# Attention value products issued in two batches a step instead of four

## The chip, the cores and the metric

The program runs on one core of one Trainium2 chip. The metric is the device time of one execution in microseconds (us); lower is better. All arithmetic of the attention is in float32.

## The reference, cut to what matters

The program computes one inference step of a two-layer decoder trunk: a convolution layer and then a sparse-attention layer, for 512 prompt tokens and 8 sequences of 4 sample tokens. Only the prompt attention matters here. For every query and head there are three branches, each with its own softmax and its own gate:

```
p_c = masked_softmax(q·kc*scale - slope*dist)   # compressed keys
p_s = masked_softmax(q·k_sel*scale - slope*dist)   # selected blocks
p_w = masked_softmax(q·kw*scale - slope*dist)   # window
o = g0 * (p_c @ vc) + g1 * (p_s @ v_sel) + g2 * (p_w @ vw)
```

With 512 prompt tokens, blocks of 64 and 16 selected blocks, the selection takes every block, and the window of 512 covers every earlier key. Both large branches are then plain causal attention over 512 keys, each with its own keys and values (branch 0 and branch 1 below). The compressed branch has 31 keys and its weights are ready before the loop.

## The kernel before, in words

Every engine has an instruction stream of its own, written out by hand, and waits for the others through counting semaphores. The prompt attention is a loop of 8 steps `i` (line 899 for TensorE). A step treats two heads (`r` is 0 or 1), both branches `b` and all four query tiles `t` of 128 queries: 16 units `u`. Function `unit` (line 84) gives their order: units 0 to 3 are branch 0 with the early tiles t = 0, 1 of both heads, units 4 to 7 are branch 0 with the late tiles t = 2, 3, units 8 to 11 branch 1 early, units 12 to 15 branch 1 late. Tile t sees (t+1)·128 keys, so the early units have widths 128, 256, 128, 256 and the late ones 384, 512, 384, 512.

One unit goes through the engines like this:

- TensorE, `qk(i, u)` (lines 850 to 866): scores into PSUM bank u mod 4, in two matmuls (high and low part of the keys). It waits until the score of unit u-4 has been read (`sc_ready`, line 863).
- VectorE, `score(i, u)` (line 1593): adds the bias and finds the maximum. It waits for `qk_done` (line 1587).
- ScalarE, `exp(i, u)` (line 1258): exponential and row sum.
- VectorE, `invert(i, u)` (L1599) and `normalize(i, u)` (L1608): reciprocal of the sum, weights times reciprocal times gate.
- TensorE, `transpose(i, u)` (L874): t+1 transposes into PSUM bank 4 or 5. It waits for the normalised weights and until the copy of unit u-2 has freed the bank (`pt_kept`, line 872).
- ScalarE, `copy_weights(i, u)` (L1272): the transposed weights to SBUF, into `PTA` (early tiles, one buffer per branch) or `PTB` (late tiles, one buffer for both branches).
- TensorE, `pv(i, m)` (lines 877 to 897): the value products of four units 4m to 4m+3. m = 0 is branch 0 early, 1 branch 0 late, 2 branch 1 early, 3 branch 1 late. `pv(i, 0)` begins with the compressed branch (L888). All four add into one bank, 6 + i mod 2. An early batch has 8 matmuls of width 256, a late one 16 (L895); as float32 each leaves two records, so the trace shows x16 and x32. A batch waits for `pt_kept` of its last unit.

The streams are offset against each other. In turn u TensorE issues `qk(u)`, `transpose(u-5)` and sometimes a batch; ScalarE `copy_weights(u-5)`, then `exp(u)` (lines 1276 to 1281); VectorE `score(u)`, `normalize(u-2)`, `invert(u-1)`, and in turn 8 `gate_heads(i-1)` (L1620), which reads the finished bank of the step before (lines 1622 to 1636). For u below 5 the transposes and copies are those of units 11 to 15 of the step before. TensorE's batches stand behind the transpose of turns 2, 6, 10 and 14: `pv(i-1, 2)`, `pv(i-1, 3)`, `pv(i, 0)`, `pv(i, 1)`.

Four other waits hang on `pv_done`: ScalarE's copies of units 4 and 12 (`PTB` free, lines 1265 to 1268), its copies of units 0 and 8 (`PTA` free, line 1270), VectorE's `gate_heads`, and GpSimd's `compressed(i)` (line 1897), which copies the compressed weights of the next step into `PT` once `pv(i-1, 0)` has read them. GpSimd then makes the two bias tables of the step (`distance`, L1891), the first when unit 13 of the step before has been scored, the second when unit 15 has been. Step 0 makes its tables earlier. GpSimd's query preparation (L1878, L1882) runs one step ahead.

Of the kernel before, what the change touches and what calls it, by code (L numbers as in the profile page):

```python
# [95 lines left out]
def build(nc, io):  # L96
    ctx = ExitStack()
    with ctx:
# [460 lines left out]
        def _(pe):  # L559
# [290 lines left out]
            def qk(i, u, gp):  # L850
                r, b, t = unit(u)
                n = (t + 1) * P
                q = QS[i % 2][r][:, t * P:(t + 1) * P]
                if u < 4 and u % 2 == 0:
                    pe.wait_ge(ql_set, 2 * i + r + 1)
                if u == 0 and i == 0:
                    pe.wait_ge(kl_ready, 4)
                elif u == 8 and i == 0:
                    pe.wait_ge(kl1_ready, 4)
                elif u == 8 and i == 4:  # L860
                    pe.wait_ge(kl1_last, 4)
                if u >= 4 or i >= 1:
                    pe.wait_ge(sc_ready, 16 * i + u - 3)

                nc.tensor.matmul(ps[:, u % 4, 0:n], q, KS[b][:, 2 * gp + r, 0:n], start=True, stop=False)  # L865
                nc.tensor.matmul(ps[:, u % 4, 0:n], q, KL[r][:, b, gp, 0:n], start=False, stop=True).then_inc(qk_done, 1)  # L866

            def transpose(i, u):
                t = unit(u)[2]
                pe.wait_ge(p_ready, 16 * i + u + 1)  # L870
                if u >= 2 or i >= 1:
                    pe.wait_ge(pt_kept, 16 * i + u - 1)
                for k in range(t + 1):
                    mm = nc.tensor.transpose(ps[:, 4 + u % 2, P * k:P * k + P], weights_at(u)[:, P * k:P * k + P], ident[:])  # L874
                mm.then_inc(t_done, 1)

            def pv(i, m):

                gp, b, late = i // 4, m // 2, m % 2
                bank = 6 + i % 2  # L880
                if m == 0:
                    if i == 0:
                        pe.wait_ge(cs_kept, 4)
                        pe.wait_ge(pt_zeroed, 1)
                    if i >= 2:
                        pe.wait_ge(og, i - 1)
                    pe.wait_ge(pc_set, i + 1)
                    nc.tensor.matmul(ps[:, bank], vcd[:, gp, :], PT[:, 0, :], start=True, stop=False)  # L888
                pe.wait_ge(pt_kept, 16 * i + 4 * m + 4)
                for k in range(2 + 2 * late):  # L890
                    first = max(k, 2 * late)
                    for j in range(4):
                        v = b * GROUPS * HD + gp * P + 32 * j
                        src = (PTB[:, j // 2, k] if late else PTA[:, b, j // 2, k])[:, first % 2:2, :]
                        mm = nc.tensor.matmul(ps[32 * j:32 * j + 32, bank, P * first:P * (2 + 2 * late)], V[:, k, v:v + 32],  # L895
                                              src.rearrange("p t q -> p (t q)"), start=False, stop=(b == late == 1 and k == 3))
                mm.then_inc(pv_done, 1)

            for i in range(8):
                for u in range(16):  # L900
                    qk(i, u, i // 4)
                    if u >= 5:
                        transpose(i, u - 5)
                    elif i >= 1:
                        transpose(i - 1, u + 11)
                    if u % 4 == 2:
                        if u >= 8:
                            pv(i, u // 4 - 2)
                        elif i >= 1:
                            pv(i - 1, u // 4 + 2)  # L910
            for u in range(11, 16):
                transpose(7, u)
            pv(7, 2)
# [1155 lines left out]
```

## Time and profile before

| what | value |
|---|---|
| median of 3 runs | 976.23 us (974.93 to 977.27) |
| the profiled execution, its own time | 977.37 us |
| its span, first to last instruction | 974.2 us |
| attention loop, from first scores to last value product | about 714 to 878 us of the span |
| mean granted TensorE clock | 0.973 |

The span is the profiled time less 3.2 us around it. Times in the rows are counted from the start of the span. A row of the timeline gives start, duration, engine, line, operation, output<-input, shape, and in square brackets how long the engine had been idle before it and who released it. Neighbouring rows of one engine may overlap a little, since the engines pipeline.

### The profile page before, as it was taken

Reading aid. Unit: us, or ns where it says so; the run is one execution under the profiler, and the core shown is the slowest. Engines: PE = TensorE matmul, PEld = TensorE weight load, DVE = VectorE, ACT = ScalarE, POOL = GpSimd, SP = SyncE. Lnnn points to the kernel's source line nnn. Section 1 sums busy time; section 2 is a strip of 40 time slices with the busy share of each in tenths; the row PEclk is TensorE's granted clock in tenths of the full one; section 3 lists DMA queues with packets and bytes.
Section 4 is the critical chain, followed back from the end, with each engine's and each line's share of the span. In section 5 each row is a group of like instructions: output and inputs, shape, how many; then the busy total and the mean of one; then the engine's idle time right before and its main releaser. Section 6 shows DMA issues by size and latency. Waiting matters only on the chain.

```text
span 974.2 us, 19724 instructions
## 1 busy us (share of the span) xinstructions
PE 900.1 (92%) x7364; PEld 772.1 (79%) x7364; DVE 630.0 (65%) x1461; ACT 426.7 (44%) x835; POOL 391.7 (40%) x372
## 2 busy tenths in 40 slices
PE   4999999999999859999799999999988888889995
PEld 3999999999999639999799957999965655664574
DVE  4699999999999589320572122334469899874513
ACT  5545554544554286321332102225457777771102
POOL 2698887888788578001020000600045332300000
PEclk9999999999999979999899999999889999999998
DMA  9335533553452720351058104321055000315002
GB/s 370 109 110 138 179 117 111 151 172 108 122 166 82 253 117 1 130 183 83 1 205 205 23 1 168 122 88 60 28 165 193 1 1 1 110 28 233 1 1 92
DMA packets 43022, 107.84 MB, mean 111 GB/s; under 512 B 20674, under 2 KB 21730, under 8 KB 38530
## 3 DMA queue, kind: packets, MB, share of 16 engines
q1 hardware_dynamic: 42658, 106.20, 33.4%
q8 instruction: 58, 0.95, 0.4%
q10 hardware_dynamic: 288, 0.54, 0.2%
q14 instruction: 18, 0.15, 0.0%
HBM read 81.87 MB, written 12.17 MB: 97 GB/s over the span
## 4 chain that ended last, share of the span: by engine, by line
PE 82%; DVE 7%; issue 4%; POOL 3%; ACT 2%; DMA 0%; ACTq 0%; DVEq 0%
PE ps L594 56%; PE ps L987 6%; PE ps L895 3%; POOL C L1831 3%; PE ps L874 3%; PE ps L771 3%; PE ps L617 2%; DVE S L1608 1%; PE ps L865 1%; DVE C L1414 1%; PE ps L866 1%; PE ps L835 1%; PE ps L563 1%; DVE SX L1608 1%; PE ps L888 1%
## 5 line engine op out<-in xcount | busy, mean ns | idle before, releaser
L1357 DVE SCALAR_TENSOR_TENSOR ps<-VP,tapc,ps 128x512 f32<-128x512 f32 x245 | 184.6, 753 | 9.0 <-ACT ps L1114 4.0
L594 PE MATMUL ps<-Hh,ringAh 128*128 128x256 f32 (+1 forms) x768 | 161.2, 291 | 4.8 <-DVE Xl L1335 4.7
L594 PE MATMUL ps<-Hh,ringAl 128*128 128x256 f32 (+1 forms) x768 | 159.4, 289 | 0.0
L594 PE MATMUL ps<-Xl,ringAh 128*128 128x256 f32 (+1 forms) x768 | 158.1, 287 | 0.0
L1786 POOL TENSOR_TENSOR ringAl<-ringA,ringAh 128x1024 fp32r<-128x1024 f32 x48 | 114.8, 2409 | 58.4 <-ACT ringAh L1080 51.1
L594 PEld LDWEIGHTS ps<-Hh,ringAh 128*128 128x128 f32 x768 | 123.3, 189 | 17.8 <-issue 17.8
L594 PEld LDWEIGHTS ps<-Xl,ringAh 128*128 128x128 f32 x768 | 123.9, 189 | 0.0
L594 PEld LDWEIGHTS ps<-Hh,ringAl 128*128 128x128 f32 x768 | 123.1, 189 | 0.0
L594 PE MATMUL ps<-Hh,ringEh 128*128 128x256 f32 (+1 forms) x384 | 84.1, 302 | 7.1 <-DVE ringEl L1457 4.6
L594 PE MATMUL ps<-Hh,ringEl 128*128 128x256 f32 (+1 forms) x384 | 82.6, 298 | 0.0
L1080 ACT ACTIVATE ringAh<-ringA 128x1024 fp32r<-128x1024 f32 x48 | 50.6, 1061 | 61.1 <-PE ps L594 57.8
L1457 DVE TENSOR_TENSOR ringEl<-ringE,ringEh 128x1024 fp32r<-128x1024 f32 x22 | 29.9, 1361 | 66.1 <-ACT ringEh L1181 66.1
L594 PEld LDWEIGHTS ps<-Hh,ringEh 128*128 128x128 f32 x384 | 65.0, 199 | 8.1 <-issue 8.0
L594 PEld LDWEIGHTS ps<-Hh,ringEl 128*128 128x128 f32 x384 | 64.8, 198 | 0.0
L594 PE MATMUL ps<-Ch,ringCh 128*128 128x256 f32 (+1 forms) x256 | 54.8, 296 | 5.6 <-ACT Ch L1168 5.1
L1365 DVE SCALAR_TENSOR_TENSOR ps<-VP,tapc,ps 128x512 f32<-128x512 f32 x75 | 56.2, 750 | 0.0
L594 PE MATMUL ps<-Hl,ringEh 128*128 128x256 f32 (+1 forms) x256 | 54.6, 296 | 0.0
L594 PE MATMUL ps<-Ch,ringCl 128*128 128x256 f32 (+1 forms) x256 | 53.4, 290 | 0.0
L594 PE MATMUL ps<-Cl,ringCh 128*128 128x256 f32 (+1 forms) x256 | 53.0, 289 | 0.0
L1891 POOL TENSOR_TENSOR bias<-dist,slopes 128x512 f32<-128x512 f32 x16 | 17.9, 1120 | 86.2 <-PE ps L594 55.8
L865 PE MATMUL ps<-KS,QS 128*128 128x128 f32 (+3 forms) x128 | 51.0, 399 | 0.9 <-POOL QS L1882 0.9
L1758 POOL TENSOR_TENSOR prod<-VS,tapc 128x248 f32<-128x248 f32 x64 | 47.3, 780 | 3.2 <-DVE VS L1379 3.2
(254 smaller groups left out, 1957.6 us busy)
## 6 DMA issues: line engine op xcount, KB each, us to landing
ringA<-in_w_a SPq DMA_DIRECT2D x16, 1536.0 KB, 6.7
G<-VP SPq DMA_DIRECT2D x60, 256.0 KB, 4.8
ringE<-in_w_f SPq DMA_DIRECT2D x24, 512.0 KB, 3.6
ringC<-in_w_c SPq DMA_DIRECT2D x8, 1024.0 KB, 5.4
cache_cmp<-in_cache_cmp SPq DMA_DIRECT2D x32, 128.0 KB, 2.9
cache_sel<-in_cache_sel SPq DMA_DIRECT2D x16, 256.0 KB, 3.0
cache_win<-in_cache_win SPq DMA_DIRECT2D x1, 4096.0 KB, 16.7
out_win_s<-in_win_state SPq DMA_DIRECT2D x1, 4032.0 KB, 16.4
```

What stands on the lines that cost most here:

```text
L594: mm = nc.tensor.matmul(dst, w, x[:, cols], start=begins, stop=ends)
L771: mm = nc.tensor.matmul(ps[:, 4 + kv, 0:SEQS * GROUPS * NCS], w, cmpm[:, m, :, a:a + NCS], start=first, stop=last)
L865: nc.tensor.matmul(ps[:, u % 4, 0:n], q, KS[b][:, 2 * gp + r, 0:n], start=True, stop=False)
L874: mm = nc.tensor.transpose(ps[:, 4 + u % 2, P * k:P * k + P], weights_at(u)[:, P * k:P * k + P], ident[:])
L895: mm = nc.tensor.matmul(ps[32 * j:32 * j + 32, bank, P * first:P * (2 + 2 * late)], V[:, k, v:v + 32], src.rearrange("p t q -> p (t q)"), ...
L987: mm = nc.tensor.matmul(dst, w_o(n)[:, k, :], ZT[:, k, cols], start=(k == 0), stop=(k == KT - 1))
L1080: nc.scalar.activation(ringAh[:, j], ringA[:, par, j], ACT.Copy).then_inc(wAh_ready, 1)
L1357: nc.vector.scalar_tensor_tensor(acc[:] if k == last else ps[:, 7], src, w, ps[:, 7], ALU.mult, ALU.add).then_inc(near_step, 1)
L1365: nc.vector.scalar_tensor_tensor(dst, VP[:, par, k:k + NP_], tapc[:, par, k:k + 1], ps[:, 6], ALU.mult, ALU.add).then_inc(kept_step, 1)
L1457: nc.vector.tensor_tensor(ringEl[:, n % 3], ringE[:, n % 3], ringEh[n % 2][:].bitcast(F32), ALU.subtract).then_inc(wEl_ready, 1)
L1758: op = nc.gpsimd.tensor_tensor(dst, win, w, ALU.mult)
L1786: nc.gpsimd.tensor_tensor(ringAl[:, par, j], ringA[:, par, j], ringAh[:, j].bitcast(F32), ALU.subtract).then_inc(wAl_ready, 1)
```

## The change

The four batches of a step are issued in two places instead of four. Batches 0 and 1 (branch 0, early and late tiles) both stand behind the transpose of turn 14; batches 2 and 3 of the step before (branch 1) both stand behind the transpose of turn 6. Nothing is added or taken away, no wait is changed, and the last two batches behind the loop stay where they are.

```diff
@@ -903,11 +903,12 @@
                         transpose(i, u - 5)
                     elif i >= 1:
                         transpose(i - 1, u + 11)
-                    if u % 4 == 2:
-                        if u >= 8:
-                            pv(i, u // 4 - 2)
-                        elif i >= 1:
-                            pv(i - 1, u // 4 + 2)
+                    if u == 14:
+                        pv(i, 0)
+                        pv(i, 1)
+                    elif u == 6 and i >= 1:
+                        pv(i - 1, 2)
+                        pv(i - 1, 3)
             for u in range(11, 16):
                 transpose(7, u)
             pv(7, 2)
```

## Rows read from the trace of the kernel before

**Rows 1.** Windows of a step each: length, PE, PEld, DVE, ACT, POOL busy, clock, DMA.

```profile
788.80:808.27 19.47, 16.93 (x175) 11.72 (x178) 17.69 (x83) 15.00 (x50) 6.99 (x9) 1.00 0.00 1
808.27:827.97 19.70, 16.95 (x175) 11.73 (x178) 17.91 (x83) 14.99 (x50) 6.98 (x9) 1.00 0.00 1
```

**Rows 2.** The chain of waits in one step: start, duration, work that set the end.

```profile
802.46 1.65 PE ps L895 x32
...
806.78 0.63 PE ps L874 x4
807.41 0.86 PE ps L888 x2
808.27 0.79 PE ps L895 x16
...
811.88 1.65 PE ps L895 x32
813.53 0.43 PE ps L865
813.96 0.24 PE ps L866
```

**Rows 3.** Timeline, VectorE: L1593 scores units 7, 11, 15, 3; L1599 inverts, L1608 normalises.

```profile
804.68 0.15 DVE L1599 RECIPROCAL gsc<-rsum 128x1 f32<-128x1 f32 x1
...
804.82 0.69 DVE L1593 CUSTOM_DVE_ANT_0 SX<-ps,bias 128x512 f32<-128x512 f32 x1
...
809.54 0.42 DVE L1593 CUSTOM_DVE_ANT_0 S<-ps,bias 128x256 f32<-128x256 f32 x1 [0.78 <-issue]
...
809.88 0.41 DVE L1608 TENSOR_SCALAR S<-S,gsc,gpair 128x256 f32<-128x256 f32 x1
...
814.25 0.69 DVE L1593 CUSTOM_DVE_ANT_0 SX<-ps,bias 128x512 f32<-128x512 f32 x1 [0.92 <-issue]
...
820.01 0.41 DVE L1593 CUSTOM_DVE_ANT_0 S<-ps,bias 128x256 f32<-128x256 f32 x1
```

**Rows 4.** Timeline, ScalarE: read-out of unit 10, copy 6, exponential 11, copy 7.

```profile
808.98 0.19 ACT L1258 ACTIVATION_READ_ACCUMULATOR S<-S,nmax 128x1 f32 x1
...
809.86 0.49 ACT L1272 ACTIVATE PTB<-ps 128x384 f32<-128x384 f32 x1 [0.69 <-PE ps L874]
810.25 0.50 ACT L1258 ACTIVATE S<-S,nmax 128x256 f32<-128x256 f32 x1
...
810.74 0.59 ACT L1272 ACTIVATE PTB<-ps 128x512 f32<-128x512 f32 x1
```

**Rows 5.** Timeline, TensorE: end of qk(7), transpose 9, end of qk(3), transpose 1.

```profile
804.38 0.40 PE L866 MATMUL ps<-KL,QS 128*128 128x512 f32 x1
...
811.47 0.41 PE L874 MATMUL ps<-ident,S 128*128 128x128 f32 x2
...
817.78 0.28 PE L866 MATMUL ps<-KL,QS 128*128 128x256 f32 x1
...
821.73 0.44 PE L874 MATMUL ps<-ident,S 128*128 128x128 f32 x2 [0.71 <-DVE S L1608]
```

**Rows 6.** Timeline, GpSimd: copy of the compressed weights, first bias table.

```profile
809.26 0.61 POOL L1902 COPY PT<-PCT 64x512 f32 x1 [7.45 <-PE ps L895]
811.99 1.05 POOL L1891 TENSOR_TENSOR bias<-dist,slopes 128x512 f32<-128x512 f32 x1 [2.12 <-DVE nmax L1593]
```

**Rows 7.** Windows of 2 us in step 0, columns as in rows 1.

```profile
720.00:722.00 2.00, 0.61 (x4) 0.41 (x3) 2.00 (x9) 1.21 (x4) 1.80 (x4) 1.00 0.84 212
...
728.00:730.00 2.00, 2.00 (x20) 1.23 (x13) 0.00 (x0) 0.00 (x0) 0.60 (x1) 0.50 0.78 201
```

**Rows 8.** Timeline of VectorE in step 0: score of unit 11.

```profile
730.01 0.42 DVE L1593 CUSTOM_DVE_ANT_0 S<-ps,bias 128x256 f32<-128x256 f32 x1 [3.62 <-issue]
```

**Rows 9.** The chain of waits in step 0, columns as in rows 2: batch 0.

```profile
726.09 1.71 PE ps L888 x2
727.80 1.44 PE ps L895 x16
```

## The prediction

> **What bounds the kernel now.** The change touches only the prompt attention, so I went from the windows of that stage to the chain of waits, then to the timelines of the engines around one step. The windows [rows 1] show two steps in the middle of the loop: each takes 19.5 to 19.7 us, VectorE is busy 17.7 to 17.9 of them, TensorE 16.9, ScalarE 15.0, and the granted clock is 1.00, the 2.4 GHz level. No engine is full. VectorE is nearest, and what it lacks is 1.8 us a step. The timeline of VectorE [rows 3] shows where: 0.78 us idle ahead of score 11 and 0.92 us ahead of score 15, 1.70 together. Both stand right behind a value batch on TensorE. The chain [rows 2] says why: transpose 5 ends at 807.41, batch 0 takes 0.86 + 0.79 = 1.65 us, and only then comes qk(11), on which score 11 waits; batch 1 takes 1.65 us from 811.88, qk(15) ends at 814.20, score 15 starts at 814.25. So the loop is VectorE's work plus the places where a batch stands ahead of the scores that VectorE wants next. TensorE's total work is not the question; its order is.
>
> Batches in turns 2 and 6 cost less. In turn 2, qk(3) ends at 818.06 [rows 5] and score 3 starts at 820.01 [rows 3]: 1.95 us of slack. In turn 6, batch 3 ends at 804.11 [rows 2], qk(7) at 804.78 [rows 5], and score 7 starts at 804.82 [rows 3], just when the reciprocal ahead of it ends (804.83). There TensorE and VectorE arrive together: no idle time, and no slack either.
>
> **The change part by part**, for steps 1 to 7, with the clocks of this step.
>
> Turn 2 loses batch 2 (0.79 us). Score 3 has 1.95 us of slack already, so this gains nothing. It could gain if transpose 1 came earlier, but that waits for VectorE's normalised weights (0.71 us idle, released by L1608) [rows 5]. Cost 0.
>
> Turn 6 gets batch 2 ahead of batch 3, both behind transpose 1. The pair takes 0.79 + 1.65 = 2.44 us in place of 1.65 [rows 2]. qk(7) comes 0.79 us later; with no slack at score 7 all of it becomes idle time of VectorE. Cost +0.79 a step. Bounds: 0, if something hides it; 0.79 is the top, since the start of the pair stays with transpose 1.
>
> Turn 10 loses batch 0 (1.65 us). qk(11) then follows transpose 5 and could start score 11 at 807.41 + 0.48 = 807.89 (0.48 us from the end of batch 0 to score 11, as now), before VectorE is free. So the 0.78 us ahead of score 11 goes, and score 11 starts at 808.76.
>
> Turn 14 gets batch 0 ahead of batch 1. The pair takes 1.65 + 1.65 = 3.30 us. What matters is when it can start. Transpose 9, ahead of it, needs the bank that copy 7 frees: in the trace that copy ends at 811.33 [rows 4] and the transpose starts at 811.47 [rows 5]. So the start hangs on ScalarE's row copy 6, exponential 11, copy 7, which has no gap from 809.86 on and had a gap of 0.69 us in front of it, waiting for transpose 6, which was behind batch 0. Without batch 0 there transpose 6 is early, the read-out of unit 10 ends at 809.17 (808.98 + 0.19), copy 6 follows at once, and exponential 11, wanted at about 809.56, finds its score ready (score 11 runs from 808.76 to about 809.2). The row moves forward by 0.69 us and no more: ScalarE becomes the limit. The pair starts at 811.88 - 0.69 = 811.19 and ends at 814.49 in place of 813.53, 0.96 later. Score 15 moves from 814.25 to 815.21. VectorE, which ends its earlier work at 812.55 now, idles 2.66 us there in place of 0.78 + 0.92. Cost 1.65 - 0.69 = +0.96 a step. Below: -0.28, if ScalarE's row did not matter and normalisation 9 alone (809.88 + 0.41 - 0.78 = 809.51) set transpose 9, which puts the pair at about 809.95 and gives 1.93 us back against the 1.65. Above: +1.65, if nothing is given back. I take 0.96, from the idle time that the row itself shows.
>
> GpSimd has one wait that moves. `compressed` waits for batch 0, now over at 812.84 in place of 809.06. Its copy (0.61 us) starts some 0.2 us after, ending at about 813.7, and the first bias table (1.05 us), queued behind it and so far started at 811.99 [rows 6], ends at about 815.0. Score 0 of the next step needs it after score 15, which starts at 815.21, so 1 us stays free. Cost 0; with another 1 us of delay it would begin to cost. ScalarE's waits for free buffers come 3 turns or more behind their batches, and `gate_heads` stands behind score 8, whose qk is behind turn 6 in TensorE's queue: 0 each. SyncE's waits on these counts only start weight loads for much later: 0.
>
> Step 0 is different: its clock is half in part [rows 7], and batch 0 there takes 1.71 + 1.44 = 3.15 us [rows 9], with VectorE idle 3.62 us [rows 8]. It has no turn 6 pair. Moved, batch 0 costs 1.65 us (clock back at 2.4 GHz) to 3.15 us, and at most 3.62 us of idle time goes. By the nearest rows that is -2.0 to +3.2 us; transposes 5 to 9 at half clock eat most of what is freed, so I take 0.
>
> A page of the Trainium skill speaks for the change: Perfetto Trace Analysis, Matmul Optimizations, says that TensorE scales its power with use and that matmuls should be issued back to back in batches. By that rule the clock would gain; the windows of the middle steps are at 1.00 already [rows 1], so by the rows it has nothing to give there, and in step 0 no more than the bound above.
>
> Sum: 7 × 0.79 = 5.5, 7 × 0.96 = 6.7, step 0 at 0: +12.2 us on the profiled execution's 977.37 us, 989.6. That execution is 1.14 us above the median, so **988.4 us** against 976.23, 1.2% slower.
>
> **The rivals.**
>
> ScalarE does not hold the pair back. The start is set by normalisation 9, turn 14 gives 0.28 back, turn 6 costs 0.79: 7 × 0.51 = 3.6 us, 979.8 us. For it: ScalarE is busy only 15.0 of 19.6 us. Against it: its row is without a gap just there [rows 4].
>
> Faster: the pairs hide behind four banks of scores computed ahead. Then the stall at score 11 is gone (0.78 × 8 = 6.2 us), the one at score 15 stays 0.92, and turn 6 costs nothing: 970.0 us. It decides at one point: score 15 would start at 813.47, so the pair must start at 813.47 - 0.72 - 3.30 = 809.45, just ahead of the end of normalisation 9 at 809.51. VectorE would have to be quicker by half a us before it. The rows of turn 6, where score 7 has no slack, speak against it too.
>
> The clock falls. It fell in step 0 after TensorE had been busy 0.61 of 2 us [rows 7]; with the pairs apart, TensorE waits longer between them. If some 4 us a step ran at the 1.2 GHz level, 2 us a step are added, 14 in all: 1002 us. Against it: the stretch between the pairs still holds some 2.8 us of scores and transposes in 3.8 us. The Trainium skill, TensorE: Matmul & The Clock Gate, on depth-cycling of the PSUM queue, tells of such small idle gaps bringing the clock down; no middle step here shows it.
>
> No change: both costs and gains smaller than seen, the stall merely moves from one score to another, within 0.2% (2 us, about what a measurement can tell) of 976.2.
>
> **How the numbers follow.** My forecast has 0.68; its own range is 985 (half of turn 6 hidden, a us off for step 0) to 996 us (nothing given back in turn 14 and step 0 at +3: 7 × 2.44 + 3 = 20). ScalarE no limit 0.12, clock 0.05: together slower 0.85. No change 0.07, faster 0.08. The range 979 to 995 takes in the forecast's bounds and the first rival.
>
> **What would show it.** Score 7 with 0.7 to 0.8 us idle ahead of it; score 11 with none; score 15 with about 2.7; middle steps of 21.3 us with VectorE's busy time unchanged; copies 6 and 7 without a gap, and transpose 9 starting right behind copy 7. I am wrong if the pair in turn 14 starts well before 811.2 on this step's clock, if score 7 does not wait, or if the clock leaves 1.00.

## The result and the profile after

| | before | changed |
|---|---|---|
| median | 976.75 us (4 runs, 974.93 to 977.28) | 988.07 us (4 runs, 985.88 to 989.13) |
| the profiled execution | 977.37 us, span 974.2 | 989.13 us, span 986.5 |
| VectorE busy in the span | 630.0 us | 628.7 us |

The ratio is 1.0121, 95% interval 1.0089 to 1.0153: slower by 1.2%, 11.3 us by the medians. The forecast was 988.4 us. The sum came out right, but by errors that cancel: three of its terms were too large (the two pairs and step 0), and one that was put at nothing, the clock, cost 3.2 us.

The windows of two neighbouring middle steps of the changed kernel, from one step's score 0 to the next one's (length, then PE, PEld, DVE, ACT, POOL busy, clock, DMA; for [rows 1]):

```profile
800.05:820.87 20.82, 16.73 (x171) 11.67 (x170) 17.55 (x84) 14.97 (x49) 6.96 (x10) 1.00 0.01 2
820.87:843.55 22.68, 18.36 (x171) 12.37 (x170) 17.80 (x85) 14.97 (x49) 6.96 (x10) 0.92 0.00 1
```

VectorE is busy 17.55 and 17.80 us, about as long as before (17.69 and 17.91), so the steps grew by idle time. But they are not alike: 20.8 and 22.7 us, where the forecast had 21.3 for all, and in the longer one the granted clock is 0.92. VectorE's timeline (L1594 is the score; for [rows 3]) shows scores 7, 11 and 15 of step 4 and score 7 of step 5:

```profile
809.58 0.69 DVE L1594 CUSTOM_DVE_ANT_0 SX<-ps,bias 128x512 f32<-128x512 f32 x1 [0.65 <-issue]
...
813.44 0.42 DVE L1594 CUSTOM_DVE_ANT_0 S<-ps,bias 128x256 f32<-128x256 f32 x1
...
819.72 0.69 DVE L1594 CUSTOM_DVE_ANT_0 SX<-ps,bias 128x512 f32<-128x512 f32 x1 [2.54 <-issue]
...
832.27 0.69 DVE L1594 CUSTOM_DVE_ANT_0 SX<-ps,bias 128x512 f32<-128x512 f32 x1 [2.27 <-issue]
```

Score 11 no longer waits, score 15 waits 2.54 us (2.52 to 2.54 in every one of steps 2 to 7, 2.61 in step 1). Score 7 waits 0.65 us in steps 2, 4 and 6, but 2.26 us in step 3 and 2.27 us in step 5; in step 7 it waits 1.56 us, where it had 0.91 before. The chain of waits (start, duration, work; for [rows 2]) shows the pairs themselves, turn 6 and turn 14 of step 4 and turn 6 of step 5:

```profile
806.56 2.30 PE ps L895 x48
...
815.84 0.86 PE ps L888 x2
816.70 2.30 PE ps L895 x48
```

```profile
827.63 3.83 PE ps L895 x48
```

The same 24 matmuls (48 records) take 2.30 us once and 3.83 us the other time. The windows of 2 us around the long one (columns as above) say why:

```profile
826.00:828.00 2.00, 1.28 (x13) 0.65 (x16) 2.00 (x9) 1.28 (x4) 0.99 (x1) 1.00 0.00 0
828.00:830.00 2.00, 2.00 (x32) 1.14 (x28) 2.00 (x11) 1.92 (x7) 0.00 (x0) 0.56 0.00 0
830.00:832.00 2.00, 2.00 (x22) 1.13 (x15) 0.00 (x0) 0.36 (x2) 0.00 (x0) 0.59 0.00 0
```

The granted clock goes from 1.00 to 0.56 and 0.59, most of that time at the 1.2 GHz level, within 1 us of the start of the pair (827.63). Such a drop in one of steps 1 to 7 is called a fall below. No middle step of the kernel before left 1.00 (windows of 20 us from 750 to 870 all show it).

ScalarE and GpSimd ahead of the pair in turn 14 (for [rows 4] and [rows 6]; exponential is L1259, copy L1273, in step 4):

```profile
813.75 0.19 ACT L1259 ACTIVATION_READ_ACCUMULATOR S<-S,nmax 128x1 f32 x1
813.84 0.47 ACT L1273 ACTIVATE PTB<-ps 128x384 f32<-128x384 f32 x1
814.21 0.50 ACT L1259 ACTIVATE S<-S,nmax 128x256 f32<-128x256 f32 x1
...
814.70 0.58 ACT L1273 ACTIVATE PTB<-ps 128x512 f32<-128x512 f32 x1
```

```profile
817.69 0.60 POOL L1903 COPY PT<-PCT 64x512 f32 x1 [11.78 <-PE ps L895]
818.54 1.04 POOL L1892 TENSOR_TENSOR bias<-dist,slopes 128x512 f32<-128x512 f32 x1 [0.25 <-POOL PT L1903]
```

The transpose of unit 9 follows copy 7 (TensorE's timeline, for [rows 5]):

```profile
815.43 0.41 PE L874 MATMUL ps<-ident,S 128*128 128x128 f32 x2 [0.19 <-ACT PTB L1273]
```

Copies 6 and 7 have no gap ahead of them any more, and transpose 9 starts 0.15 us behind the end of copy 7 (815.28), as forecast. The bias table is now released by the copy in front of it, ends at 819.58, and is needed at 820.87: hidden.

Two rulers serve below. The **loop time** is from score 0 of step 0 to score 15 of step 7 in a profile: 714.97 to 871.55 before, 156.6 us; 714.19 to 882.73 after, 168.5 us, +12.0. And **the waits of single scores**, which in steps 2 to 6 mostly agree within 0.02 us, except where the clock falls. The loop time is of one execution each; the medians beside it are of all runs.

### The profile page after: what moved, and what is told of

The parts are those of the page before. It is cut to its first block, busy times and chain, and to the rows that moved or that the text cites. A ratio compares the mean times of both kernels' runs of the same rounds, so it can differ in the third digit from the quotient of the medians.

```text
span 986.5 us, 19724 instructions
## 1 busy us (share of the span) xinstructions
PE 902.4 (91%) x7364; PEld 774.1 (78%) x7364; DVE 628.7 (64%) x1461; ACT 426.6 (43%) x835; POOL 391.1 (40%) x372
## 4 chain that ended last, share of the span: by engine, by line
PE 79%; DVE 8%; issue 6%; ACT 3%; POOL 3%; DVEq 0%; DMA 0%; ACTq 0%
PE ps L594 55%; PE ps L988 6%; PE ps L895 3%; POOL C L1832 3%; PE ps L771 3%; PE ps L617 2%; PE ps L563 2%; PE ps L874 1%; DVE S L1609 1%; DVE SX L1609 1%; PE ps L835 1%; ACT S L1259 1%; PE ps L767 1%; PE ps L865 1%; ACT PTB L1273 1%
## 5 line engine op out<-in xcount | busy, mean ns | idle before, releaser
L1594 DVE CUSTOM_DVE_ANT_0 SX<-ps,bias 128x384 f32<-128x384 f32 x64 | 39.6, 619 | 30.0 <-issue 29.9
L874 PE MATMUL ps<-ident,SX 128*128 128x128 f32 x224 | 38.0, 289 | 18.9 <-ACT PTA L1273 7.0
```

Source lines behind the costliest of these rows:

```text
L1594: nc.vector.tensor_tensor_reduce(weights_at(u)[:, 0:n], ps[:, u % 4, 0:n], bias[:, r, NP_ - n:NP_], -1.0, 3e38, ALU.add, ALU.min, nmax[:, ...
```

## The experiments

The theory after the result: VectorE waits for whatever TensorE work stands ahead of its next scores; in turn 14 ScalarE's copies set the start of the pair; and turn 2 without its batch lets the clock fall later in the step. The median of the kernel before is always that of its runs beside the experiment, so it differs a little from place to place.

**Each pair alone.** Turn 6 only (this and the next edit are against the changed kernel):

```diff
-                    if u == 14:
-                        pv(i, 0)
+                    if u == 10:
+                        pv(i, 0)
+                    elif u == 14:
                         pv(i, 1)
```

> Only the pair in turn 6 (batches 2 and 3); batches 0 and 1 stand in turns 10 and 14 as before. Theory (two causes in turn 6: 0.65 us more TensorE work ahead of qk(7), and a clock that falls there in some steps because turn 2 has lost its batch): score 11 keeps its 0.78 us idle and score 15 its 0.9, score 7 waits 0.65 us in steps 2, 4, 6 and about 2.3 us in two or three steps whose pair runs at the 1.2 GHz level. Six steps at 0.65 are 3.9 us, two falls at 1.6 are 3.2: +7 us on the kernel before. Rival (only the added work counts, the falls need the pair of turn 14 as well): score 7 waits 0.65 us in every step, clock 1.00, +4 us.

Measured: 983.14 us against 977.95, ratio 1.0056 (1.0025 to 1.0086); 5.2 us by the medians; loop time 163.8 us, +7.2, where +7 was expected. Score 7 waits 0.65 us in steps 2, 3, 4 and 6, 1.73 in step 1 and, in VectorE's timeline, 2.33 in step 5:

```profile
830.20 0.69 DVE L1595 CUSTOM_DVE_ANT_0 SX<-ps,bias 128x512 f32<-128x512 f32 x1 [2.33 <-issue]
```

Scores 11 and 15 keep their 0.78 and 0.9. In steps 1 and 5 the clock falls; the others are at 1.00. So the pair in turn 6 costs 0.65 us, and the clock falls without the pair of turn 14, in two steps of seven. The total work of TensorE is that of the kernel before: the place counts. Turn 14 only:

```diff
-                    elif u == 6 and i >= 1:
+                    elif u == 2 and i >= 1:
                         pv(i - 1, 2)
+                    elif u == 6 and i >= 1:
                         pv(i - 1, 3)
```

> Only the pair in turn 14 (batches 0 and 1); batches 2 and 3 stand in turns 2 and 6 as before. Theory (ScalarE's row of copy 6, exponential 11, copy 7 gives back 0.8 us of the batch's place): score 7 without a wait, score 11 none, score 15 2.5 us idle in place of 0.78 + 0.92, +0.71 us in each of steps 2 to 7, about +1 in step 1, -0.6 in step 0: +4.7 us, clock 1.00 in steps 1 to 7. Rival (the falling clock comes from TensorE's gaps ahead of the pair of turn 14): the clock falls in some steps here too, +8 us.

Measured: 982.45 us against 977.95, ratio 1.0055 (1.0027 to 1.0082); 4.5 us by the medians; loop time 161.7 us, +5.1. VectorE's scores 7, 11 and 15 of step 4:

```profile
807.43 0.69 DVE L1595 CUSTOM_DVE_ANT_0 SX<-ps,bias 128x512 f32<-128x512 f32 x1
...
811.29 0.42 DVE L1595 CUSTOM_DVE_ANT_0 S<-ps,bias 128x256 f32<-128x256 f32 x1
...
817.56 0.69 DVE L1595 CUSTOM_DVE_ANT_0 SX<-ps,bias 128x512 f32<-128x512 f32 x1 [2.52 <-issue]
```

From score 7 to score 15 that is 10.13 us, against 9.43 before [rows 3]: +0.70. The other steps from 2 to 7 give 0.70 to 0.73, but for step 5 with 0.83, at a clock of 1.00. Score 7 waits in no step but the last (0.91, as before), and the clock stays at 1.00 in the windows of 20 us from 750 to 870. The loop times of the two parts, +7.2 and +5.1, add up to 12.3, against the change's 12.0, with two falls on either side. By the medians they add up to 9.7 against 11.3 us.

**Work back in turn 2.** The changed kernel with batch 2's products issued once more, in turn 2, into the free value bank, with nothing reading them:

```diff
+                        nc.tensor.matmul(ps[32 * j:32 * j + 32, 7 - i % 2, P * k:2 * P], V[:, k, v:v + 32],
+                                         src.rearrange("p t q -> p (t q)"), start=(k == 0), stop=(k == 1))
...
+                    if u == 2 and i >= 1:
+                        fill(i - 1, 2)
                     if u == 14:
```

> The changed kernel with eight extra matmuls in turn 2: batch 2's products once more, into the value bank that is free at that time, with nothing reading them; batch 2 itself stays in the pair of turn 6. TensorE does 0.8 us more work a step. Theory (the clock falls at turn 6 because turn 2 has lost its batch): no fall, score 7 waits 0.65 us in every one of steps 2 to 6, two falls of 1.6 us go, 3 us faster than the changed kernel, 985 against 988 us. Rival (the pair itself brings the clock down, or the state of turn 14): the falls stay, score 7 still waits 2.3 us in every second step, same time as the changed kernel or later.

Measured: 986.90 us (984.77 to 987.51), ratio to before 1.0100 (1.0056 to 1.0144). Score 7 waits 0.64 or 0.65 us in all of steps 2 to 6, 1.57 in step 7 as in the changed kernel. Step 5, whose score 7 had waited 2.27 us:

```profile
830.68 0.69 DVE L1609 CUSTOM_DVE_ANT_0 SX<-ps,bias 128x512 f32<-128x512 f32 x1 [0.64 <-issue]
```

Its loop time is 165.6 us, 3.0 less than the changed kernel's profile, with more work on TensorE. By the medians the gain is less than the 3 us expected: 1.2 us, or 2.4 us if each kernel is taken against the kernel before as it ran beside it (9.0 against 11.3 us). The intervals overlap, so the times don't decide; the profile does. This profile does show a fall behind the loop: the last two batches (x48) take 3.60 us in place of 2.41, as they do in the changed kernel's profile (3.66), but not in the second profile of that kernel. So with matmuls in turn 2 the clock stayed up in the loop, not at its end. One profile without a fall could be chance; the count over all profiles, further down, carries this.

**Less work, no pairs.** The kernel before without batch 2; batch 3 adds its step's second count of `pv_done` itself.

```diff
-                    if u % 4 == 2:
-                        if u >= 8:
-                            pv(i, u // 4 - 2)
-                        elif i >= 1:
-                            pv(i - 1, u // 4 + 2)
+                    if u == 10:
+                        pv(i, 0)
+                    elif u == 14:
+                        pv(i, 1)
+                    elif u == 6 and i >= 1:
+                        pv(i - 1, 3)
...
-            pv(7, 2)
```

> The kernel before with batch 2 left out (branch 1 of the two early tiles is missing from the output); batch 3 stays in turn 6, 0 in 10, 1 in 14, no pairs at all. Theory (missing work in turn 2 lets the clock fall): in some steps batch 3 runs at the 1.2 GHz level, 3.3 us in place of 1.65, and score 7 waits about 1.6 us there; 2 to 5 us later than the kernel before although there is less work. Rival (a pair is needed for the fall): clock 1.00 in steps 1 to 7, score 7 without a wait, the time of the kernel before, or up to 1 us less at the end of the loop where batch 2 of step 7 is missing.

One execution: 972.14 us. The 2 to 5 us more than the kernel before that were expected did not show, but its runs beside this one spread from 969.9 to 979.3 us, so the time decides nothing. The loop takes 156.7 us (710.74 to 867.47), as in the kernel before (156.6): batch 2's matmuls are gone, and nothing was gained. The profile does: TensorE's timeline has batch 3 of step 2 (issued in step 3) at 2.80 us in place of 1.72, and score 7 behind it waits:

```profile
777.34 2.80 PE L895 MATMUL ps<-PTB,V 128*32 128x256 f32 x32
```

```profile
781.34 0.69 DVE L1595 CUSTOM_DVE_ANT_0 SX<-ps,bias 128x512 f32<-128x512 f32 x1 [1.56 <-issue]
```

The granted clock is 0.50 in the window of 2 us from 778. One step of seven, and no pair anywhere. A pair is not needed for the fall; the missing batch in turn 2 is enough.

**A second profile of the changed kernel**, unchanged:

> The changed kernel once more, for a second profile of it. Theory (the clock falls at turn 6 in some steps, not tied to which): again 1 to 3 steps whose score 7 waits about 2.3 us and the others 0.65, not necessarily steps 3 and 5; score 15 waits 2.5 us in all; time 986 to 989 us. Rival (the two falls were a chance event of one execution): no step with more than 0.65 us.

Measured: 987.79 us (4 runs, 986.04 to 992.78), ratio 1.0156 (1.0096 to 1.0215). One step has the long wait (step 3, 2.32 us); steps 2, 4, 5 and 6 wait 0.64 or 0.65 us, step 1 not at all and step 7 1.56 us, as in the first profile. The rival is out, and so is any fixed place of the falls: the first profile had one in step 5 as well. Loop time 167.2 us.

**What sets the start of the pair in turn 14.** The changed kernel with ScalarE's copy 7 ahead of exponential 11:

```diff
                 for u in range(16):
-                    if u >= 5:
+                    if u == 11:
+                        copy_weights(i, 6)
+                        copy_weights(i, 7)
+                    elif u == 12:
+                        pass
+                    elif u >= 5:
                         copy_weights(i, u - 5)
```

> The changed kernel with one swap on ScalarE: copy 7 stands ahead of exponential 11 in place of behind it. Nothing else moves. Theory (the pair of turn 14 starts when copy 7 frees the bank for transpose 9): in the changed kernel exponential 11 takes 0.49 us between the two copies, but copy 7 needs transpose 7, which ends at 814.32, so copy 7 can come from 814.70 to about 814.4; the pair starts 0.3 us earlier, score 15 idles about 2.2 us in place of 2.53, eight steps give 2.4 us: 985.7 against 988.1 us. Rival (normalisation 9 or TensorE's own order sets the start): score 15 keeps its 2.53 us and the time stays.

Measured: 984.60 us (7 runs, 980.56 to 985.88), ratio to before 1.0091 (1.0056 to 1.0126), 3.2 us less than the unchanged kernel's 987.79. ScalarE and VectorE in step 4:

```profile
814.83 1.12 ACT L1273 ACTIVATE PTB<-ps 128x384 f32<-128x384 f32 x2
815.85 0.50 ACT L1259 ACTIVATE S<-S,nmax 128x256 f32<-128x256 f32 x1
```

```profile
816.47 0.16 DVE L1605 RECIPROCAL gsc<-rsum 128x1 f32<-128x1 f32 x1 [0.44 <-ACT S L1259]
...
820.38 0.69 DVE L1599 CUSTOM_DVE_ANT_0 SX<-ps,bias 128x512 f32<-128x512 f32 x1 [1.62 <-issue]
```

From score 11 to score 15 it is 5.95 us in place of 6.28 (814.43 and 813.44 to 819.72): the pair comes 0.33 us earlier, the 0.3 expected, and transpose 9 again starts 0.14 us behind the end of copy 7 (816.09 and 815.95). Score 15 waits 1.62 us and not the expected 2.2, because part of VectorE's idle time now lies earlier, where its reciprocal waits for the later exponential (0.44). The wait of one score is no measure of a gain; its start is. Loop time 164.8 us with one fall, 2.3 us under that of the second profile, also with one.

**The opposite direction.** If the place of a batch is the cost, smaller pieces should be faster than the kernel before. The compressed product goes to turn 4, batch 1 is cut by key blocks (against the kernel before; `pv` gets a list of its key blocks):

```diff
-                    if u % 4 == 2:
-                        if u >= 8:
-                            pv(i, u // 4 - 2)
-                        elif i >= 1:
-                            pv(i - 1, u // 4 + 2)
+                    if u == 4 and i >= 1:
+                        compressed_product(i)
+                    if u == 10:
+                        if i == 0:
+                            compressed_product(0)
+                        pv(i, 0)
+                    elif u == 14:
+                        pv(i, 1, (0, 1))
+                    elif u == 15:
+                        pv(i, 1, (2,))
+                    elif u == 0 and i >= 1:
+                        pv(i - 1, 1, (3,))
+                    elif u == 2 and i >= 1:
+                        pv(i - 1, 2)
+                    elif u == 6 and i >= 1:
+                        pv(i - 1, 3)
+            pv(7, 1, (3,))
```

> The opposite of the change: the value products in smaller pieces. The compressed product (0.86 us) stands in turn 4 in place of turn 10 (in step 0 it stays), batch 1 is cut into its four key blocks: two in turn 14, one in turn 15, one in turn 0 of the next step; batches 2, 0 and 3 stay in turns 2, 10 and 6. Theory (VectorE waits for just the TensorE work that stands ahead of its next scores): score 11 loses its 0.78 us and score 15 0.8 of its 0.92, nothing new at score 7: -1.6 us a step, -11 us in all, 967 against 978 us. Rival (VectorE's work is the bound and the stalls only move): a stall of 0.4 to 0.8 us comes back at score 0 or score 7 of the next step, -5 us or less.

Measured: 969.45 us (10 runs) against 976.30, ratio 0.9932 (0.9905 to 0.9959): faster than both kernels. 6.9 us by the medians; loop time 147.7 us, -8.9, where 11 were expected. The scores 11 and 15 of step 4, and the windows of that step:

```profile
804.13 0.41 DVE L1609 CUSTOM_DVE_ANT_0 S<-ps,bias 128x256 f32<-128x256 f32 x1
...
807.94 0.69 DVE L1609 CUSTOM_DVE_ANT_0 SX<-ps,bias 128x512 f32<-128x512 f32 x1
```

```profile
791.01:809.14 18.13, 17.34 (x175) 11.69 (x175) 17.98 (x85) 15.03 (x49) 7.00 (x10) 1.00 0.01 2
```

VectorE is busy 17.98 of 18.13 us. The loop is bound by VectorE now, and the order of TensorE's batches has nothing more to give in these steps. Both waits are gone and none has come back elsewhere in steps 2 to 6, so the stalls did not merely move. The gain is less than expected because VectorE's own busy time in this step grew by 0.30 us (17.68 from 795.93 to 815.40 before); why is not shown. Then each part alone. The compressed product only (against the spread version):

```diff
                     elif u == 14:
-                        pv(i, 1, (0, 1))
-                    elif u == 15:
-                        pv(i, 1, (2,))
-                    elif u == 0 and i >= 1:
-                        pv(i - 1, 1, (3,))
+                        pv(i, 1)
...
-            pv(7, 1, (3,))
```

> One part of the spread version alone: the compressed product (0.86 us) stands in turn 4 in place of turn 10 from step 1 on; all batches stay where the kernel before has them. Theory (score 11 waits 0.78 us because 1.65 us stand ahead of its scores; 0.79 would be hidden): score 11 without a wait, score 15 about as before because VectorE arrives 0.8 us earlier but TensorE does too, since its work of turns 11 to 14 runs without gaps behind batch 0: -0.8 us a step, -5.5 us. Rival (the stall moves to score 15, as the pair of turn 14 showed that ScalarE's copies hold transpose 9 back): score 15 waits 0.1 to 0.4 us longer, -3 us.

Measured: 971.93 us against 976.91, ratio 0.9956 (0.9930 to 0.9981), 5.0 us by the medians; loop time 152.4 us, -4.2. Scores 11 and 15 of step 4:

```profile
809.30 0.41 DVE L1604 CUSTOM_DVE_ANT_0 S<-ps,bias 128x256 f32<-128x256 f32 x1
...
813.75 0.69 DVE L1604 CUSTOM_DVE_ANT_0 SX<-ps,bias 128x512 f32<-128x512 f32 x1 [0.68 <-issue]
```

Score 11 has lost its wait, and that of score 15 has not grown but shrunk (0.68 for 0.92 us): the rival, a stall that moves there, is out. A step (score 0 to score 15) takes 17.61 us in place of 18.32. Batch 1 cut only (against the spread version):

```diff
-                    if u == 4 and i >= 1:
-                        compressed_product(i)
                     if u == 10:
-                        if i == 0:
-                            compressed_product(0)
+                        compressed_product(i)
                         pv(i, 0)
```

> The other part alone: batch 1 cut into its key blocks, two in turn 14, one in turn 15, one in turn 0 of the next step; the compressed product stays with batch 0 in turn 10. Theory: score 11 keeps its 0.78 us, score 15 waits 0 to 0.3 us in place of 0.92, nothing else moves: -0.7 us a step, -5 us; with the other part that makes the -9.6 us of the spread version's profile. Rival (the pieces in turns 15 and 0 come back as a stall at score 0 or score 1): -2 us or less, and the two parts are worth more together than singly.

Measured: 971.59 us against 976.91, ratio 0.9957 (0.9929 to 0.9985), 5.3 us by the medians; loop time 151.3 us, -5.3. Scores 11 and 15 of step 4:

```profile
805.78 0.42 DVE L1606 CUSTOM_DVE_ANT_0 S<-ps,bias 128x256 f32<-128x256 f32 x1 [0.78 <-issue]
...
809.83 0.69 DVE L1606 CUSTOM_DVE_ANT_0 SX<-ps,bias 128x512 f32<-128x512 f32 x1 [0.27 <-issue]
```

A step takes 17.60 us. The parts alone save 0.71 and 0.72 us a step, together 1.39 (16.93 us in the spread version): they add up. Over the whole loop it is 4.2 and 5.3 against 8.9 us. The medians (5.0 and 5.3 against 6.9 us) are too coarse for this.

## Why the prediction was right, point by point

**What bounds the loop** (VectorE's work plus the places where a batch stands ahead of its next scores): right in the middle steps. It explains the slower kernel and gave a faster one, until VectorE was full.

**Turn 2, cost 0**: wrong, and the one step that failed by mechanism. The time of batch 2 was indeed hidden there, and removing it gained nothing. But it was taken as free to remove. By the forecast's own last sign ("if the clock leaves 1.00") it was wrong here. Without batch 2 in turn 2 the clock falls in the loop, at turn 6: in two steps of the changed kernel's first profile, one of the second, two with the pair of turn 6 alone, one with batch 2 left out, one with copy 7 first; in none of the profiles that have matmuls in turn 2 (the kernel before, the pair of turn 14 alone, the extra products, the three spread versions). That is at least one fall in each of five profiles without them, and none in six with them; most kernels have one profile only. A fall with a pair costs 1.6 us (2.27 less 0.65), so 3.2 us in the first profile. The forecast had the clock as a rival with 0.05 and 14 us; it came, at a quarter of that price, and in turn 6 rather than between the pairs as a whole. Its argument against it was misread from the rows: "some 2.8 us of scores and transposes in 3.8 us". The stretch between the pairs is 8.4 us long in the changed kernel (798.18 to 806.56) and holds 5.74 us of TensorE work, of which the 2 us from 4 to 6 us behind score 0 hold 0.65.

**Turn 6, +0.79**: right mechanism, a size too large: 0.65 us, since the two batches back to back take 2.30 us and not 0.79 + 1.65 = 2.44. In step 1 score 7 had slack and did not wait.

**Turn 14, +0.96**: right mechanism, with both sizes a little off: 0.70 us. The pair takes 0.86 + 2.30 = 3.16 us (3.30 forecast), and it starts 6.26 us after score 7 (815.84 less 809.58) where batch 1 started 7.06 us after it (811.88 less 804.82): 0.80 us earlier, against the 0.69 of ScalarE's gap. Nearly all of the difference is that the forecast let copy 6 start when the read-out of unit 10 ends, while it starts 0.10 us before that (813.84 against 813.94). 3.16 - 1.65 - 0.80 = 0.71. That ScalarE's copies set the start is shown by the run with copy 7 first. The wait of score 15 was forecast at 2.66 us and measured at 2.54. That is 0.84 more than 0.78 + 0.92, but the cost is 0.71, since VectorE's other work from score 7 to score 15 shrank by 0.13 us.

**GpSimd, 0**: right. **Step 0, 0**: it took 0.65 us less, from score 0 to score 15 (20.03 to 19.38 us), inside the bounds.

**The sum**, loop time of the first profile: turn 14 in steps 2 to 7, 6 × 0.71 = 4.3; turn 6 in the same steps, 6 × 0.65 = 3.9; the two falls 3.2; step 1, +1.2 in all; step 0, -0.7: 11.9 of the 12.0 us measured. The forecast of 12.2 had 7 × (0.14 + 0.25) = 2.7 us too much in the two pairs and 0.7 too much in step 0, and it lacked the 3.2 us of the clock. That these nearly cancel is luck; the direction and the two pairs are not.

The Trainium skill, Perfetto Trace Analysis, Matmul Optimizations, says that TensorE scales its power with use and that matmuls should therefore be issued back to back in batches. The batches did run back to back and saved 0.14 us a pair, but joining them emptied the stretch that they came from, and there the clock fell (0.56 from 828 to 830): the advice alone would have kept the clock up, and here the trace disagrees. The Trainium skill, TensorE: Matmul & The Clock Gate, on depth-cycling of the PSUM queue, describes a clock that swings between its two levels because TensorE idles briefly between groups of matmuls. The falls here are of that kind, though short gaps alone did not cause one: the kernel before also has one of 0.71 us there [rows 5], at a clock of 1.00.

## What to carry to other kernels

Where an in-order engine feeds another through a short queue of buffers, the price of a block of work is not its length but how much of it stands ahead of the consumer's next item beyond that item's slack: read the slack at each place, and cut or move a block so that no piece exceeds it. Work that is hidden can still hold something up, here the clock of TensorE; before taking hidden matmuls out of a stretch where TensorE has little to do, put a price on a fall of the clock. And when an edit in one direction costs what the slack says, try the opposite one: it gave 0.7% here, until the consumer was full.

## What the runs showed of the hardware that was not expected

The clock fell in seven of the 35 steps 1 to 7 in five profiles of kernels without matmuls in turn 2, and each time in an odd step (1, 3 or 5). In the kernel before, steps 3 and 5 take 9.12 us from score 0 to score 7, steps 2, 4 and 6 take 8.89: in the odd ones the normalisation of unit 15 of the step before takes 0.83 in place of 0.58 us (from 777.69 in step 3 and from 797.39 in step 4). That leaves TensorE's thin stretch longer in odd steps, but it doesn't say which of them will fall. The second profile of the changed kernel has one with a fall and one without. Its windows from 4 to 8 us behind score 0, of step 3 (777.38) and step 5 (820.95), columns as above:

```profile
781.38:783.38 2.00, 0.65 (x3) 0.36 (x3) 2.00 (x6) 1.76 (x6) 1.86 (x3) 1.00 0.00 0
783.38:785.38 2.00, 1.66 (x21) 1.06 (x25) 2.00 (x11) 1.20 (x5) 0.13 (x1) 0.69 0.03 8
...
824.95:826.95 2.00, 0.65 (x3) 0.36 (x3) 2.00 (x6) 1.75 (x6) 1.86 (x3) 1.00 0.00 0
826.95:828.95 2.00, 1.68 (x30) 1.10 (x34) 2.00 (x11) 1.21 (x5) 0.11 (x1) 1.00 0.00 0
```

In the five windows of 2 us before these TensorE is busy 1.81, 2.00, 2.00, 1.27 and 1.54 us in step 3, and 1.82, 2.00, 2.00, 1.26 and 1.54 in step 5. So TensorE did the same in both, and yet the clock fell in the one and stayed at 1.00 in the other: what the engine is busy with in these 12 us does not alone decide. The profiles show falls only where the stretch has lost its batch; which steps get one remains open.

Two batches of different tiles, 24 matmuls, take 2.30 us back to back and 2.44 us apart (0.79 and 1.65) by the chain of waits, at the same clock.
